# A hybrid recurrent and mixture-of-experts layer on one core: rows of h kept in SBUF to the end, inputs counted tile by tile, and half of the row scaling on ScalarE

### What is the reference?

```python
def rmsnorm(x, w):
    y = x * lax.rsqrt(jnp.mean(x * x, axis=-1, keepdims=True) + 1e-6)
    return y * w

hn = rmsnorm(x, norm_mix_w)
proj = hn @ w_in                       # 1024 -> 4104 columns
...                                    # two recurrent mixers -> mix
h = x + mix @ w_out
xn = rmsnorm(h, norm_moe_w)
# router: every row takes 2 of 64 experts; y1, y2 are their outputs:
#   (silu(xn @ w_gate[e]) * (xn @ w_up[e])) @ w_down[e]
h = h + gate1 * y1 + gate2 * y2
out = rmsnorm(h, final_norm_w)
```

### What does the change do?

- Trunk: each of the eight row tiles of a half has a semaphore of its own. The masks are loaded behind the first four row tiles, and only the VectorE copy that reads them waits for them. Tiles 1, 3, 5 and 7 of a half are scaled by ScalarE, tile 1 and 3 behind all squares and factors of the half, tiles 5 and 7 between its high-part copies; tiles 0, 2, 4 and 6 stay on VectorE.
- Experts: for the first slot the rows are split ahead of the weights, on both engines.
- Combine: all 16 tiles of h have a place of their own. Tiles 8 to 15 lie in the first two weight buffers of the experts and are loaded once the weights of the last slot have been split. The load of the expert rows no longer stands behind a load of h, and waits for nothing but the sums that read its buffer.

```diff
 (trunk, SyncE)
 def load_x(half, first):
     for t in range(first, first + 4):
         sp.dma_start(X8[t], a["x"][bass.ds(half * HALF + t * P, P), :])\
-            .then_inc(N.sem["xa" if first == 0 else "xb"], 16)
+            .then_inc(N.sem[f"x{t}"], 16)
 sp.dma_start(cst[:], a["consts"][:, 0:C_TRUNK]).then_inc(N.sem["const"], 16)
-sp.dma_start(H["o"][:], a["masks"]).then_inc(N.sem["const"], 16)
...
 load(0, 0)
 load_x(0, 0)
+sp.dma_start(H["o"][:], a["masks"]).then_inc(N.sem["mask"], 16)
 load_x(0, 4)
 (trunk, ScalarE; const also 192 -> 176 on VectorE and TensorE)
-act.wait_ge(N.sem["const"], 192)
+act.wait_ge(N.sem["const"], 176)
...
 for t_ in range(NC):
-    if t_ % 4 == 0:
-        n.wait("xa" if t_ == 0 else "xb", 64)
+    n.wait(f"x{t_}", 16)
...
+def odd(t_):
+    n.wait("newton", 4 * (t_ // 4) + 4)
+    n.done(A(X8[t_], X8[t_], ACT.Copy, scale=ss[:, 5, t_:t_ + 1]), "xo")
+odd(1)
 for j in range(16):
+    if j in (0, 4, 8):
+        odd(j // 2 + 3)
     n.wait("hTf", j + 1)
...
 (trunk, VectorE)
-V.tensor_copy(msk[:], H["o"][:])
...
 dve.wait_ge(N.sem["once"], 3)
+dve.wait_ge(N.sem["mask"], 16)
+V.tensor_copy(msk[:], H["o"][:])
...
-    n.done(V.tensor_scalar(X8[t_], X8[t_], ss[:, 5, t_:t_ + 1], None, ALU.mult), "xs")
+    if t_ % 2 == 0:
+        n.done(V.tensor_scalar(X8[t_], X8[t_], ss[:, 5, t_:t_ + 1], None, ALU.mult), "xs")
 (trunk, TensorE)
-    n.wait("xs", t_ + 1)
+    n.wait("xo" if t_ % 2 else "xs", t_ // 2 + 1)
 (experts, SyncE, behind the loads of h 0 to 7 and of the last norm's weights)
+sp.wait_ge(E["wlo"], count * 4 + 4 * NB)
+sp.nop(nofuse=True)
+for t in range(HB, NT):
+    sp.dma_start(kept["h"][t], a["h"][t * P:(t + 1) * P, :]).then_inc(kept["loaded"][t], 16)
 (experts, ScalarE; the same on VectorE with weights_lo)
+x_evac(0, 0)
 weights_hi(0, 0, 0, range(4), first=True)
-x_evac(0, 0)
 (combine, SyncE; the other engines use ht[t] for ht[i])
 if t >= NB:
-    sp.wait_ge(E[f"out{i}"], 16 * (t // NB))
-    sp.dma_start(ht[i][:], a["h"][t * P:(t + 1) * P, :]).then_inc(E[f"h{i}"], 16)
     sp.wait_ge(E["s2"], t - NB + 1)
 sp.dma_start(yt[i][:], ...).then_inc(E[f"y{i}"], 16)
 (buffers)
-h=[sb(f"h{i}", D) for i in range(HB)]
+w = [kept["w"][i][0][:].rearrange("p g k f -> p (g k f)") for i in range(NPRE)]
+h=[sb(f"h{i}", D)[:] for i in range(HB)] + [b[:, i * D:(i + 1) * D] for b in w for i in range(4)]
```

More of the change, by code:

```diff
@@ L295, in trunk @@
         N = Stages(nc, "n_", dict(
-            const=64 + 128, xa=64, xb=64, sq=8, ln=2, r0=2, newton=8, xs=8, tr=16, ht=16, ab=8, abT=2, abt=1, absb=1,
+            const=48 + 128, mask=0, **{f"x{i}": 16 for i in range(NC)}, sq=8, ln=2, r0=2, newton=8, xs=4, xo=4, tr=16, ht=16, ab=8, abT=2, abt=1, absb=1,
             hTf=16, hThi=16, gch=6, pgt=1, grt=1, grw=16, lbd=1, gact=7, gcs=1, once=3, onceact=2))
@@ L635, in _ @@
             V = nc.vector
-            dve.wait_ge(N.sem["const"], 192)
+            dve.wait_ge(N.sem["const"], 176)
             once = [0]
@@ L976, in mm3 @@
                 return mm(out, l_lo, r_hi, start=False, stop=(k == KD - 1))
-            pe.wait_ge(N.sem["const"], 192)
+            pe.wait_ge(N.sem["const"], 176)
             with pe.Fori(0, NHALF) as half:
@@ L1836, in _ @@
             for t in range(HB):
-                sp.dma_start(kept["h"][t][:], a["h"][t * P:(t + 1) * P, :]).then_inc(kept["loaded"][t], 16)
+                sp.dma_start(kept["h"][t], a["h"][t * P:(t + 1) * P, :]).then_inc(kept["loaded"][t], 16)
             sp.dma_start(kept["wn"][:], a["final_norm"].partition_broadcast(P)).then_inc(kept["params"], 16)
             sp.dma_start(kept["eps"][:], a["consts"][:, C_COL:C_COL + 6]).then_inc(kept["params"], 16)
+            sp.wait_ge(E["wlo"], count * 4 + 4 * NB)
+            sp.nop(nofuse=True)
+            for t in range(HB, NT):
+                sp.dma_start(kept["h"][t], a["h"][t * P:(t + 1) * P, :]).then_inc(kept["loaded"][t], 16)
         @block.gpsimd
@@ L2049, in combine @@
              + [f"{n}{i}" for i in range(NB) for n in ("y", "out")]}
-        E |= {f"h{i}": kept["loaded"][i] for i in range(NB)} | {"start": kept["params"]}
+        E |= {f"h{i}": kept["loaded"][i] for i in range(NT)} | {"start": kept["params"]}
         block = ctx.enter_context(nc.Block())
@@ L2070, in norm @@
                 dve.wait_ge(E["nt"], 4 * t + 4)
-                V.scalar_tensor_tensor(ht[i][:], ht[i][:], st[:, t, 7:8], wn[:], ALU.mult, ALU.mult).then_inc(E["o"], 1)
+                V.scalar_tensor_tensor(ht[t], ht[t], st[:, t, 7:8], wn[:], ALU.mult, ALU.mult).then_inc(E["o"], 1)
             for t in range(NT):
                 i = t % NB
-                dve.wait_ge(E[f"h{i}"], 16 * (t // NB + 1))
+                dve.wait_ge(E[f"h{t}"], 16)
                 dve.wait_ge(E[f"y{i}"], 16 * (t // NB + 1))
-                V.scalar_tensor_tensor(ht[i][:], yt[i][:, 0], tab[:, t, 4:5], ht[i][:], ALU.mult, ALU.add)\
+                V.scalar_tensor_tensor(ht[t], yt[i][:, 0], tab[:, t, 4:5], ht[t], ALU.mult, ALU.add)\
                     .then_inc(E["s1"], 1)
                 dve.wait_ge(E["s1"], t + 1)
-                V.scalar_tensor_tensor(ht[i][:], yt[i][:, 1], tab[:, t, 5:6], ht[i][:], ALU.mult, ALU.add)\
+                V.scalar_tensor_tensor(ht[t], yt[i][:, 1], tab[:, t, 5:6], ht[t], ALU.mult, ALU.add)\
                     .then_inc(E["s2"], 1)
@@ L2096, in _ @@
                     act.wait_ge(E["sq"], t)
-                A(junk[:], ht[i][:], ACT.Square, accum_out=y(0)).then_inc(E["sq"], 1)
+                A(junk[:], ht[t], ACT.Square, accum_out=y(0)).then_inc(E["sq"], 1)
                 act.wait_ge(E["sq"], t + 1)
@@ L2112, in _ @@
                     act.wait_ge(E["o"], t)
-                    act.dma_start(a["out"][(t - 1) * P:t * P, :], ht[(t - 1) % NB][:]).then_inc(E[f"out{(t - 1) % NB}"], 16)
+                    act.dma_start(a["out"][(t - 1) * P:t * P, :], ht[t - 1]).then_inc(E[f"out{(t - 1) % NB}"], 16)
             act.wait_ge(E["o"], NT)
-            act.dma_start(a["out"][(NT - 1) * P:, :], ht[(NT - 1) % NB][:]).then_inc(E[f"out{(NT - 1) % NB}"], 16)
+            act.dma_start(a["out"][(NT - 1) * P:, :], ht[NT - 1]).then_inc(E[f"out{(NT - 1) % NB}"], 16)
             for i in range(NB):
@@ L2127, in build @@
             if part is experts:
-                kept.update(prefetched(nc, ctx))
+                kept.update(prefetched(nc, ctx, kept))
             before = set(nc.free_semaphores)
@@ L2155, in tables, with prefetched @@
                 w0=[(nc.alloc_semaphore(f"k_gu{i}"), nc.alloc_semaphore(f"k_d{i}")) for i in range(NPRE)])
-def prefetched(nc, ctx):
+def prefetched(nc, ctx, kept):
     sb = lambda name, *shape: ctx.enter_context(nc.sbuf_tensor("k_" + name, [P, *shape], F32))
-    return dict(h=[sb(f"h{i}", D) for i in range(HB)], wn=sb("wn", D), eps=sb("eps", 6),
-                loaded=[nc.alloc_semaphore(f"k_h{i}") for i in range(HB)], params=nc.alloc_semaphore("k_params"))
+    w = [kept["w"][i][0][:].rearrange("p g k f -> p (g k f)") for i in range(NPRE)]
+    return dict(h=[sb(f"h{i}", D)[:] for i in range(HB)] + [b[:, i * D:(i + 1) * D] for b in w for i in range(4)], wn=sb("wn", D), eps=sb("eps", 6),
+                loaded=[nc.alloc_semaphore(f"k_h{i}") for i in range(NT)], params=nc.alloc_semaphore("k_params"))
 FIRST_STEPS = 7
```

### Where does the old version spend its time?

The page is one execution under the profiler, slowest core; times in us unless marked ns, Lnnn a source line. Parts: engine busy times, 40 slices in busy tenths (PEclk is TensorE's granted clock), DMA queues, the critical chain, the costliest instruction groups (busy, mean ns, idle before and its releaser), DMA issues. The chain is left out here.

```text
span 2242.6 us, 46596 instructions
## 1 busy us (share of the span) xinstructions
PE 2009.7 (90%) x15997; PEld 1581.2 (71%) x15997; DVE 1486.9 (66%) x2632; ACT 1107.3 (49%) x1831; POOL 371.2 (17%) x364
## 2 busy tenths in 40 slices
PE   5999999999799999999995999759999999999930
PEld 4878878788578787888873888637777676666620
DVE  5665847667467566575753777767777766767747
ACT  5454545454545454554443333236666555556536
POOL 0202102020011020200200000014334222222200
PEclk9999999999899999999997999869999999999975
DMA  3202011020311120201107544249999999999858
GB/s 109 66 21 66 30 52 44 21 76 21 104 39 39 37 60 20 67 29 58 45 23 284 168 146 145 87 178 356 368 361 357 366 360 348 360 353 350 331 231 367
DMA packets 104852, 366.98 MB, mean 164 GB/s; under 512 B 18640, under 2 KB 43408, under 8 KB 80144
## 3 DMA queue, kind: packets, MB, share of 16 engines
q1 hardware_dynamic: 77072, 297.85, 36.9%
q0 software_dynamic: 20736, 41.99, 4.8%
q10 hardware_dynamic: 6912, 25.17, 2.8%
HBM read 331.34 MB, written 67.14 MB: 178 GB/s over the span
## 5 line engine op out<-in xcount | busy, mean ns | idle before, releaser
L974 PE MATMUL ps<-hT_hi,W_hi 128*128 128x512 f32 x1024 | 426.7, 417 | 0.0
L976 PE MATMUL ps<-hT_hi,W_lo 128*128 128x512 f32 x1024 | 401.3, 392 | 0.0
L975 PE MATMUL ps<-hT_lo,W_hi 128*128 128x512 f32 x1024 | 400.6, 391 | 0.0
L2007 PE MATMUL e_gu<-e_w_hi,e_x_hi 128*128 128x512 f32 x512 | 227.1, 444 | 9.0 <-DVE e_x_lo L1951 9.0
L976 PEld LDWEIGHTS ps<-hT_hi,W_lo 128*128 128x128 f32 x1024 | 192.7, 188 | 41.9
L974 PEld LDWEIGHTS ps<-hT_hi,W_hi 128*128 128x128 f32 x1024 | 193.5, 189 | 38.6 <-issue 3.5
L975 PEld LDWEIGHTS ps<-hT_lo,W_hi 128*128 128x128 f32 x1024 | 193.7, 189 | 35.3 <-issue 3.4
L1944 DVE TENSOR_TENSOR e_w_lo<-e_wgu,e_w_hi 128x1024 fp32r<-128x1024 f32 x128 | 153.3, 1224 | 95.1 <-ACT e_w_hi L1894 91.6
L1944 DVE TENSOR_TENSOR e_w_lo<-k_wgu,e_w_hi 128x1024 fp32r<-128x1024 f32 x128 | 153.3, 1223 | 89.2 <-ACT e_w_hi L1894 85.6
L2009 PE MATMUL e_gu<-e_w_hi,e_x_lo 128*128 128x512 f32 x512 | 202.2, 395 | 0.0
L2008 PE MATMUL e_gu<-e_w_lo,e_x_hi 128*128 128x512 f32 x512 | 201.2, 393 | 0.0
(11 more groups left out here) (409 smaller groups left out, 3876.4 us busy)
## 6 DMA issues: line engine op xcount, KB each, us to landing
W<-in_w_proj SPq DMA_DIRECT2D x65, 512.0 KB, 3.6
k_wgu<-in_w_gate SPq DMA_DIRECT2D x32, 1024.0 KB, 9.1
k_wgu<-in_w_up SPq DMA_DIRECT2D x32, 1024.0 KB, 21.3
k_wd<-in_w_down SPq DMA_DIRECT2D x32, 1024.0 KB, 15.9
e_wgu<-in_w_gate SPq DMA_DIRECT2D x32, 1024.0 KB, 9.4
e_wgu<-in_w_up SPq DMA_DIRECT2D x32, 1024.0 KB, 21.8
e_wd<-in_w_down SPq DMA_DIRECT2D x32, 1024.0 KB, 16.1
c_y<-tmp_y SPq DMA_DIRECT2D x16, 1024.0 KB, 14.6
```

The costliest lines, as they stand in the source:

```text
L974: mm(out, l_hi, r_hi, start=(k == 0), stop=False)
L975: mm(out, l_hi, r_lo, start=False, stop=False)
L976: return mm(out, l_lo, r_hi, start=False, stop=(k == KD - 1))
L2007: mm(pgu[i % 2][:], xh, w_hi[:, k, :], start=(k == 0), stop=False)
```

### How fast was the old version?

| | us |
|---|---|
| median of 3 runs (2241.74 to 2247.24) | 2242.9 |
| the profiled execution, its own time | 2244.26 |
| its span in the trace | 2242.6 |
| PE busy (share of the span) | 2009.7 (90%) |
| DVE busy | 1486.9 (66%) |
| ACT busy | 1107.3 (49%) |
| first row tile of the trunk squared, second half's first | 15.73, 598.12 |
| first expert matmul starts | 1486.04 |
| last expert rows sent off | 2156.36 |
| first load of the combine part issued | 2163.00 |

### What did the forecast say?

The prediction took the combine part as bound first by VectorE, then from tile 10 by saturated transfers. Its terms 8.4 + 2 + 1.5 + 1 made about 13 us, giving 2230 us, between 2224 and 2237.

### Did it help?

Run time stayed within half a per cent, down by 0.37%.

The changed kernel takes 2236.76 us (median of 9 runs, 2232.44 to 2242.28) against 2245.57 us for the kernel before on the same chips: a ratio of 0.9963, 95% interval 0.9951 to 0.9976. That is some 8 us (the medians differ by 8.8 us, the ratio stands for 8.3), where 13 us were forecast. The profiled execution took 2236.32 us, its span is 2234.7 us.

The account below looks back on a forecast made before the run.

Parts of the forecast that it names:

- Combine, forecast 8.4 us: Combine part: VectorE sets the pace of 3.71 us to the end, so the last tile starts at 2224.0, not 2232.40.
- two reasons: Combine part: 4.2 MB of h, some 10 us of transfers, leave it, and loads of expert rows stop queueing behind stores.
- So they should fit: Last expert slots: the 4.2 MB of h moved there should fit, as the DMA share is 0.11 for 16 us.
- Trunk, forecast 1.5 us in the first and 1 us in the second half: Trunk: 1.5 us from an earlier first square and relieved VectorE; 1 us in the second half, where high-part copies begin late.
- a lead lost: Trunk: first square about 4 us sooner, but most is lost because ScalarE scales tile 1 only behind all eight squares.
- the relief of VectorE: Trunk, first half: VectorE is spared 0.75 us on every second tile; counted within the 1.5 us gain.
- earlier high-part copies: Trunk, second half: high-part copies begin only at 614.02, behind the late tiles; 1 us counted as gain.
- First expert slot, with the rows split ahead of the weights, forecast 2 us: Experts: first matmul waits for one quarter of the weights only, about 2.4 us sooner; counted as 2 us.

### Why was the prediction right in its direction and main term, and wrong in the trunk and at the end of the experts?

The kernel became some 8 us faster, where 13 us were forecast. The main cause of the gain is the combine part: 4.2 MB of loads of h went out of a stretch whose transfers were saturated at 421 GB/s, VectorE became the limit at 3.71 us a tile, and the part fell from 79.6 to 71.06 us. With those loads put back, each into a place of its own so that nothing waits for a store, the part took 79.5 us again and the kernel 2243.58 us; the kernel before took 2243.94 us beside it. Point by point:

- **Combine, forecast 8.4 us.** Right in mechanism and size: 8.54 us in the traces, and 71.0 to 71.2 us in every kernel that keeps h in SBUF and loads it early. The forecast gave two reasons, fewer bytes and loads of expert rows that no longer stand behind stores; with the bytes back in place the second brought nothing.
- **"So they should fit": the 4.2 MB moved to the last expert slots, forecast free.** This step failed. The transfers' busy share of 0.11 over 16 us did leave room for the bytes, but not for their end: the loads begin at 2138.16, and their last packet ends at 2160.15. The last store of expert rows, which the barrier waits for, was issued at 2154.49; its last eight packets come one at a time, most of them in turn with packets of the loads, until 2160.62, and it lands after 6.6 us in place of 3.1. The stretch from that store to the combine part grew from 6.64 to 9.15 us: 2.5 us of the 3.5 us that the landing grew by. It was 9.55 us with the combine part of the change alone, and 6.64 us with the loads moved out of the experts. This agrees with the Trainium skill, page "DMA: Bandwidth & Descriptors", section "Issuing engines are not separate DMA queues": transfers started by ScalarE, SyncE or GpSimd run on the same 16 engines and interleave, whoever issued them. So a store of GpSimd is not out of the way of loads that SyncE issued.
- **Trunk, forecast 1.5 us in the first and 1 us in the second half.** This step failed too, in the second half by its sign: 0.33 us won, 1.44 us lost. Both figures are about as large as the spread of these stretches between executions (0.8 to 0.9 us for the same code), so it is sure that the 2.5 us did not come, and a loss in the second half is likely, not certain (43.5 and 43.7 us in two traces with the change, 42.2 and 43.0 in two without). The forecast saw that tile 1 is scaled behind all squares, but took this for a lead lost, and the relief of VectorE for a gain that stays. What it left out is that TensorE takes its matmuls in order. It transposes tile 0 and then has nothing to do until ScalarE has scaled tile 1: 3.50 us in the first half, 5.44 us in the second. All that VectorE had prepared waited behind it: in the first half tile 2 was scaled at 22.13 and transposed at 28.76, after tile 1. For the second half the forecast counted on earlier high-part copies. They did begin 1.06 us sooner after the half's first square (14.84 us in place of 15.90), but the path led through TensorE's gap. There TensorE, idle from 607.68 to 613.12, also had a lower granted clock: 0.50 between 605 and 613 us and 0.62 between 613 and 620, where the kernel before, with matmuls in this time, had 0.73 and 0.76 (0.50 is the 1.2 GHz level, 1.00 the 2.4 GHz one). With all tiles scaled by VectorE the kernel took 2229.74 us; with the scaling of tiles 1 and 3 on ScalarE placed behind the fifth square it took 2229.91 us. By their ratios to the kernel before (0.9935 and 0.9939, against 0.9963) these are 5 to 6 us faster than the change as it stands, and the stretches say where: 53.17 us to the first projection became 50.87 and 49.80, and 43.68 us in the second half became 39.13 and 37.31. The Trainium skill, page "Perfetto Trace Analysis", section "Tensor Engine Instruction (MATMUL, LD_WEIGHTS)", says that the queues of ScalarE and VectorE are strictly first in, first out; the trace agrees, with a scaling whose factors were ready at 17.93 us and which began at 23.06, when the squares ahead of it were done.
- **First expert slot, with the rows split ahead of the weights, forecast 2 us.** Right: the first matmul waited 2.98 us in place of 5.44, and at the second slot 1.63 us of it were left.

So the sum of 13 us held 8.4 for the combine part, which came, 2 for the first slot, of which 1.63 came, 2.5 in the trunk that did not (a loss of 1.1 us came in its place), and no term for the end of the experts, where 2.5 us went. By these stretches the change is worth 8.54 + 1.63 + 0.33 - 1.44 - 2.51 = 6.55 us; the two traces differ by 7.9 us, and the other 1.35 us lie in code that was not changed, which varies from one execution to the next by more than that. A part of them may still belong to the new first slot: from the second slot to the last store of expert rows the two traces with the old order took 658.2 us each, the four with the new one 654.9 to 657.2 us. No run changed that order alone.

What stays open: why a few loads run on for so long. At the end of the changed kernel's experts the transfers go at about 27 GB/s for some 4 us, near a sixteenth of 421, one packet at a time; that one DMA engine is behind the others is inferred from this. The change did not bring it about: the kernel before shows the same single packets from 2144.7 to 2149.4 us, behind its own loads of h, but these end 7 us before the last store is issued. No run here tried what that engine was behind with.

### What carries over to other kernels?

Work moved to an idle engine is placed at a point of that engine's queue: ask when its input is ready, what stands ahead of it there, and which in-order engine behind it goes idle; here the same work placed three squares earlier turned a loss of 1.1 us in the two starts into a gain of 8.6 us (3.7 and 4.9) against the kernel before. Where transfers are saturated, take bytes out before reordering what is left. And bytes moved into a quiet stretch have to be done by its last transfer that somebody waits for, so add up when they end, not only whether the mean share has room.

### What did the runs show of the hardware?

The same untouched code, from the second half's first projection to the start of the experts, took 837.3, 837.5, 837.8, 840.8, 841.6 and 842.3 us in six traces, each of a different kernel; a change of 3 us in one of these traces is no finding unless the stretch that it acts in shows it. Scaling a tile of 128 x 1024 by a factor per row took 1.13 us on ScalarE and 0.75 us on VectorE. The last store of expert rows landed in 3.1 us in the two kernels where no loads ran beside it, and in 6.2 to 7.0 us in the four that load h at the end of the experts.
